# The first group's preparations in a decoder-layer kernel, in another order

### Which function is being tuned?

```python
def reference(x, positions, w_in, q_norm_g, w_uq, kv_norm_g, w_ukv, pool_w, pool_scale, w_out, ln_g, ln_b):
    # x (32, 2048, 1024) f32; w_in (1024, 2368); 4 heads of 128 + 64 (rope) columns
    h = x @ w_in
    x_q, x_kv, k_rope_raw, gate_a, u_pool, gate_b = jnp.split(h, splits, axis=-1)
    # widths 512, 256, 64, 512, 512, 512
    q = (rms_norm(x_q, q_norm_g) @ w_uq)          # 4 x (128 | 64)
    kv = (rms_norm(x_kv, kv_norm_g) @ w_ukv)      # 4 x (128 keys | 128 values)
    # rope on the 64 columns of q and on k_rope_raw; causal softmax attention
    y_a = attention(q, kv, rope(k_rope_raw)) * silu(gate_a)
    # trailing means over 2, 4, 8, 16 tokens, minus the token, per group of 128 channels
    pooled = mean_g(u_pool) - u_pool
    y_b = einsum('bsgc,gcd->bsgd', pooled, pool_w) * pool_scale * silu(gate_b)
    mix = concat([y_a, y_b]) @ w_out
    return layer_norm(alpha * x + mix, ln_g, ln_b)
```

### What does the change do?

It touches the first group, and two issue orders of loads. ScalarE makes the first group's sine table before the input chunks' evacuation, no longer after the norms. VectorE converts w_ukv ahead of the roped key, no longer behind it, and multiplies the pooling weights with their scales right after w_uq's conversion, ahead of the queries' evacuation, no longer behind them. SyncE starts the loads of w_ukv, w_uq, the pooling weights and w_ut when the fourth input-weight chunk has landed, no longer the pair after it. GpSimd issues the gate weights when the pooling weights have landed, no longer the first half of w_ut, and issues the next group's tokens ahead of w_out.

```diff
@@ sync_program
-            sp.wait_ge(d_win[4], 16)
+            sp.wait_ge(d_win[3], 16)
             sp.dma_start(out=stg_ukv, in_=w_ukv).then_inc(d_wukv, 16)
@@ pool_program
                 if n == 0:
                     add_squares(0)
-                    gp.wait_ge(d_ut[0], 16)
+                    gp.wait_ge(d_pool, 32)
                     gp.dma_start(out=w_in_bf[:, GA:GB], in_=w_in[:, GA:GB]).then_inc(d_win[6], 16)
                     gp.dma_start(out=w_in_bf[:, GB:NCH], in_=w_in[:, GB:NCH]).then_inc(d_win[7], 16)
-                    gp.wait_ge(v_wuq, 4)
-                    gp.dma_start(out=w_out_bf, in_=w_out).then_inc(d_wout, 16)
                 if n + 1 < NG:
...
+                if n == 0:
+                    gp.wait_ge(v_wuq, 4)
+                    gp.dma_start(out=w_out_bf, in_=w_out).then_inc(d_wout, 16)
@@ scalar_program
+            def sine(n):
+                act.wait_ge(v_tab, 6 * n + 6)
+                act.activation(out=tabT[:], in_=tabu[:], func=AF.Sin, scale=cols[:, 2:3]).then_inc(a_sin, 1)
+
             act.wait_ge(g_small, 2)
             act.wait_ge(d_consts, 48)
+            sine(0)
             for i in range(EARLY):
                 early_chunk(0, i)
             root_mean_squares(0)
             for n in range(NG):
                 if n > 0:
                     moments(n - 1)
-                act.wait_ge(v_tab, 6 * n + 6)
-                act.activation(out=tabT[:], in_=tabu[:], func=AF.Sin, scale=cols[:, 2:3]).then_inc(a_sin, 1)
+                    sine(n)
@@ vector_program
                 if n > 0:
                     normalise(n - 1, 1, 1)
+                else:
+                    prepare_key_value()
                 roped_key(n)
                 if n > 0:
                     finish(n - 1, 2)
-                else:
-                    prepare_key_value()
...
                 if n == 0:
                     prepare_query()
+                    prepare_pool()
                     query(n, 0)
                     rope_queries(n, 0)
                     rope_queries(n, 1)
                     for h in range(1, 4):
                         query(n, h)
-                    prepare_pool()
                     evacuate_fold()
```

### What did one profiled run look like?

One profiled execution on the slowest core, in us unless ns is written; L12 is line 12 of the kernel. 1 busy time (PEld: TensorE's weight loads), 2 busy tenths in 40 slices (PEclk: granted clock), 3 DMA queues, 4 the chain that ended last, 5 costly groups with the idle time before them and its releaser, 6 DMA issues.

```text
span 1355.4 us, 26229 instructions; the slowest of 8 cores (1353.6 to 1355.4 us)
## 1 busy us (share of the span) xinstructions
PE 1295.0 (96%) x7968; PEld 674.0 (50%) x7968; DVE 774.5 (57%) x1432; ACT 790.1 (58%) x1633; POOL 176.3 (13%) x369
## 2 busy tenths in 40 slices
PE   4589999999999999999999999999999999999996
PEld 1344454645644454554654445464564445455463
DVE  0635758275276757548248675826528675654825
ACT  2135564856754565664864556485675556566484
POOL 3002020110203011020020202011020201102010
PEclk9799999999999999999999999999999999999999
DMA  8962314022031412213024231302303232230301
GB/s 139 213 156 64 102 32 132 2 78 87 2 105 60 111 53 79 86 33 132 2 48 117 54 110 33 132 2 70 95 2 95 70 103 62 67 98 2 125 1 63
DMA packets 28646, 102.20 MB, mean 75 GB/s; under 512 B 3552, under 2 KB 3680, under 8 KB 27616
## 3 DMA queue, kind: packets, MB, share of 16 engines
q1 hardware_dynamic: 22464, 77.64, 17.2%
q0 software_dynamic: 6048, 22.87, 10.0%
HBM read 89.82 MB, written 33.55 MB: 91 GB/s over the span
## 4 chain that ended last, share of the span: by engine, by line
PE 93%; DVE 2%; issue 2%; ACT 1%; DMA 1%; POOL 1%; DVEq 0%; ACTq 0%; POOLq 0%
PE pb L340 39%; PE pb L513 17%; PE pb L434 9%; PE pb L478 8%; PE pb L476 8%; PE pb L370 6%; PE pb L360 2%; PE pb L364 2%; ACT pT L597 1%; DMA xT<-x_tr 1%; PE pb L495 1%; PE pb L329 1%; POOL pT L316 0%; PE pb L407 0%; PE pb L403 0%
## 5 line engine op out<-in xcount | busy, mean ns | idle before, releaser
L340 PE MATMUL pb<-xT,w_in_bf 128*128 128x512 bf16 x2432 | 555.4, 380 | 18.8 <-DMA xT<-x_tr 16.6
L340 PEld LDWEIGHTS pb<-xT,w_in_bf 128*128 128x128 bf16 x2432 | 235.0, 98 | 292.5 <-issue 24.2
L597 ACT ACTIVATE pT<-pb 128x512 bf16<-128x512 f32 (+3 forms) x640 | 319.2, 534 | 50.1 <-PE pb L478 33.0
L434 PE MATMUL pb<-Vaug,pT 128*128 128x129 bf16 x2176 | 228.9, 221 | 11.0 <-POOL pT L316 10.9
L434 PEld LDWEIGHTS pb<-Vaug,pT 128*128 128x128 bf16 x2176 | 169.4, 98 | 129.0 <-issue 18.7
L513 PE MATMUL pb<-w_out_bf,yT 128*128 128x512 bf16 x1024 | 226.0, 379 | 2.2 <-DVE yT L829 0.3
L476 PE MATMUL pb<-qn,Kn 128*128 128x512 bf16 (+3 forms) x640 | 222.8, 348 | 0.0
L478 PE MATMUL pb<-qr,kdup 128*128 128x512 bf16 (+3 forms) x640 | 222.2, 348 | 0.0
L316 POOL TENSOR_SCALAR_AFFINE_SELECT pT<-pT 128x128 bf16<-128x128 bf16 x256 | 77.9, 317 | 1032.4 <-ACT pT L597 1027.7
L809 DVE RECIPROCAL rs<-pb 128x2 f32<-128x2 f32 x128 | 21.7, 170 | 325.6 <-PE pb L434 321.3
L513 PEld LDWEIGHTS pb<-w_out_bf,yT 128*128 128x128 bf16 x1024 | 97.7, 97 | 120.6 <-issue 6.9
(11 more groups left out here) (92 smaller groups left out, 1125.6 us busy)
## 6 DMA issues: line engine op xcount, KB each, us to landing
xres<-x SPq DMA_DIRECT2D x64, 512.0 KB, 8.3
out<-xres SPq DMA_DIRECT2D x63, 512.0 KB, 2.7
xT<-x_tr POOLq DMA_DIRECT2D x32, 512.0 KB, 8.3
scrX<-positions SPq DMA_DIRECT2D x16, 256.0 KB, 8.9
xres<-w_ut SPq DMA_DIRECT2D x2, 1024.0 KB, 15.6
w_in_bf<-w_in POOLq DMA_DIRECT2D x2, 1024.0 KB, 14.0
w_out_bf<-w_out POOLq DMA_DIRECT2D x1, 2048.0 KB, 25.1
w_out_bf<-w_uq SPq DMA_DIRECT2D x1, 1536.0 KB, 12.7
```

The costliest lines, as they stand in the source:

```text
L340: m = pe.matmul(banks[bank][:], lhsT=w_in_bf[:, ORDER[i], kc, :], rhs=xT[:, n % 2, kc, :], start=(kc == 0), stop=(kc == 7))
L434: m = pe.matmul(banks[pb][:, g0:g0 + 129], lhsT=pT[:, step % 4, ql * 128:(ql + 1) * 128], rhs=Vaug[:, kb, h, :], start=(kb == 0 and ql % 2 ...
L597: act.activation(out=pT[:, step % 4, c0:TG], in_=banks[s % 4][:, c0:TG], func=AF.Exp, scale=SCALE).then_inc(a_exp, 1)
```

### How fast was the old version?

| what | before |
|---|---|
| time, 3 runs | 1356.14 to 1380.35 us, median 1380.06 us |
| the profiled execution | 1356.47 us, span of its slowest core 1355.4 us |
| TensorE matmul, busy | 1295.0 us (96%) |
| VectorE, busy | 774.5 us (57%) |
| ScalarE, busy | 790.1 us (58%) |
| TensorE in the first three of 40 slices (34 us each) | 4, 5, 8 tenths; 9 in nearly all later ones |
| DMA engines in the same three slices | 8, 9, 6 tenths |
| median of the load from issue to landing: w_ukv, w_uq, a half of w_ut | 6.8, 12.7, 15.6 us |

### What did the forecast say?

TensorE limits once input chunks run (96% of the span); before, it waits for VectorE's serial work. Folded chunks 11 us earlier, less 3 us for loads, about 8 us off 1356, gave 1348 us; range 1341 to 1373.

### Faster or slower?

The edit saved 0.68% of the run time.

The changed kernel takes 1346.65 us (median of 4 runs, 1345.81 to 1348.01). Its ratio to the kernel before is 0.9932, 95% interval [0.9908, 0.9956]: 9.4 us less than the 1356.04 us that is the mean of the two runs of before at 1355.93 and 1356.14.

A forecast was written before the change was run, and what follows sets the result against it.

The forecast's parts named there:

- All three terms of the sum: First group: keys some 5 us earlier, 5.46 us of waiting for the pooling product gone, 3 us charged for load order.
- an offset that did not come: Whole kernel: runs before spread from 1356.14 to 1380.35 us, so the range has to carry such an offset.
- The main cause, which the forecast named second: Ahead of the folds: pooling product (0.89 us) moves under TensorE's query work, so the 5.46 us wait goes.
- The keys' earlier start: VectorE's key work: early table and w_ukv conversion let the keys leave from about 38.5 us instead of 43.56.
- The charge for the load order: Input loads: w_ukv's early load overlaps the key/value input weights while the DMA engines are full; 3 us charged.
- The loads that now come ahead of the norms' logarithm and of the gates: ScalarE: the extra table load (1.28 us) falls into gaps.
- The folded chunks' start: First chunk using folded weights: from 71.69 us to near 60, 11 us earlier, before the 3 us charge.

The follow-up runs named there:

- the five variants: Changed kernel with load orders back 1345.91, pooling product back 1353.43, table and conversion back 1349.80, table alone back 1349.00; kernel before with pooling product moved 1350.28 us.
- the second trace of the kernel before: The kernel before, no edit, traced again: 1380.12 us in one run.

### Why was the prediction right or wrong?

The forecast was 1348 us, about 8 us off 1356, from the first group alone; the kernel takes 1346.65 us, and the ratio of 0.9932 is 9 us of 1356. Direction, place and the order of size were right. All three terms of the sum were mis-sized, and their errors ran against each other; and the upper end of the range rested on an offset that did not come.

**The main cause, which the forecast named second.** The pooling weights' product stood behind VectorE's query work, and TensorE's eight fold steps waited for it: 5.46 us idle. Moved ahead of the queries, and with nothing else changed, it brought the folded chunks (the first that use the folded weights) 6.9 us earlier and the kernel to 1350.28 us; put back behind the queries in the changed kernel, it made them 7.1 us later and the kernel 1353.43 us. So it is two thirds of the 10.3 us by which those chunks moved (from 55.04 to 44.77 us after TensorE's first input chunk, mean over the cores). The forecast took 5.46 us for it. It is worth more, as the folds, which had begun at the low clock (a granted clock of 0.50, that is 1.2 GHz) after the idle time, now follow the queries and take 7.31 us, not 9.5 to 10.1; the casts behind them become the limit.

**The keys' earlier start: the step that failed.** The forecast had the keys leave 5 us earlier, from the early sine table and the early conversion of w_ukv, and carried that to the folded chunks. With both put back in the changed kernel the query products start 5.0 us later, which is the forecast's size, but the folded chunks only 3.3 us, and the kernel takes 1349.80 us, 3.2 us more. The step that failed is that a gain on VectorE's chain would pass through the query products at full size: TensorE, early with the keys, idles longer for w_uq (5.79 us, not 2.20) and starts the queries at the low clock, so that these take 7.35 us instead of 5.34, and VectorE waits 1.31 and 1.02 us for the first of them, where it waits 0.47 and 0.17 with both put back. These 1.69 us are what is lost between 5.0 and 3.3. The low clock took a part of the gain earlier too: the roped key starts 1.7 us earlier, not the 2.4 of the forecast, as TensorE makes the key's rope chunk at the low clock on six of the eight cores (3.40 us on core 0, 1.89 in the kernel before). The windows of the changed kernel on core 0 show both, with the granted clock in the third column from the end:

```profile
33.00:34.00 1.00, 1.00 (x4) 0.40 (x3) 0.00 (x0) 0.91 (x4) 0.00 (x0) 0.50 1.24 231
...
40.00:45.00 5.00, 0.12 (x1) 0.14 (x2) 4.82 (x10) 0.42 (x1) 0.96 (x2) 0.72 1.03 238
45.00:50.00 5.00, 5.00 (x15) 1.81 (x14) 2.60 (x7) 0.00 (x0) 0.53 (x1) 0.60 1.02 179
50.00:55.00 5.00, 5.00 (x38) 3.91 (x37) 4.81 (x8) 0.00 (x0) 0.00 (x0) 1.00 1.00 166
...
46.00:47.00 1.00, 1.00 (x4) 0.33 (x3) 0.15 (x1) 0.00 (x0) 0.00 (x0) 0.50 1.05 180
...
49.00:50.00 1.00, 1.00 (x6) 0.48 (x5) 0.94 (x3) 0.00 (x0) 0.00 (x0) 1.00 1.16 205
```

**The charge for the load order: 3 us forecast, 0.9 or nothing measured.** The early issue of w_ukv was to hold up the key/value input weights. TensorE does wait for these, 0.61 to 1.54 us on five of the cores; but with the old load orders it waits 0.69 to 1.75 us on three of them, and putting the orders back brought the folded chunks only 0.94 us earlier (1345.91 us). With the sine table and the conversion at their old places and the pooling product at its new one, the load orders alone made no difference: folded chunks at 48.07 us with the new ones, 48.15 with the old. The new order does not help either: with the old one, w_ukv was converted before the key chunk was there.

**The early table removed a wait that the forecast did not see.** Before, ScalarE's first instruction was a load of its function table, 1.28 us, between the first chunk's end and its evacuation, and TensorE's third chunk waited for ScalarE behind it (0.48 us on core 0). Now the load comes with the sine, while TensorE still makes the first chunk. The loads that now come ahead of the norms' logarithm and of the gates, one more in all, are hidden, as forecast.

**The folded chunks' start.** Forecast 11 us earlier ahead of the charge and 8 with it, measured 10.3 as a mean over the cores, with VectorE's query work and casts as the limit, as forecast. Too much for the keys, too little for the pooling product and too much for the loads nearly cancelled, so it is in part luck that 1348 lies 1.4 us from the time. The time, which is that of the slowest core, fell by 9.4 us and so by less than the mean: the cores' folded chunks now start 42.5 to 45.9 us after the first chunk, before 54.6 to 55.6.

**The range and the base.** 1341 to 1373 us held the time, but its upper part was there for the 24 us by which some runs of the kernel before are longer. That offset was taken to carry over, a step that failed too: 10 of 19 timed runs of the kernel before have it, none of the four of the changed kernel, and none of the 21 of the five variants (one of them, at 1437.71 us, is longer by another amount). Whether the new order keeps it away, or chance does, was not settled. And the gain that was argued, 8 us, belongs to 1356, not to the 1380.06 us given as the median: against that median the same forecast reads as 32 us, for which no row was shown, and the measured gain is 9.4.

### What carries over to other kernels?

Where one engine prepares things in sequence, order them by which one leaves the bottleneck engine idle: a product of 0.89 us, placed behind 8 us of other work, cost 7 us. A wait that is removed can come back as a longer wait one step on, here for w_uq (5.79 us, not 2.20), and the matmuls behind it can start at the lower clock, as they did here; price a gain on the chain at the next join, not where it arises. Before a load is moved forward, see whether its consumer waits for it or for something else.

### What did the runs show of the hardware?

Behind idle stretches of about 5 to 7.5 us TensorE began at a granted clock of 0.50, that is 1.2 GHz, and the idle time was paid for twice: with the pooling product back behind the queries, 5.32 us of wait and then 9.72 instead of 7.31 us for the folds. Shorter ones did it at times: ahead of the rope chunk of the key TensorE waited 1.8 to 2.8 us for GpSimd in the changed kernel, and it made that chunk in 2.98 to 3.40 us on six cores and in 1.89 us on two.

A third value, 0.81, stood in the second trace of the kernel before on two cores of a die, from about 68 to about 230 us, and made their spans 24 us longer than those of their neighbours. The Trainium skill ("TensorE: Matmul & The Clock Gate", Part 1) describes a peak-current limiter that takes a whole die to 13/16 of the clock and holds it there while the load lasts. The value agrees (13/16 is 0.8125); the extent does not: two cores of the four had it, and it ended while TensorE stayed busy. The measurement decides.

A table load of ScalarE took 1.28 us, and the instruction behind it started 1.29 us after the load's start, with ScalarE idle ahead of the load (16.73 us) and right behind another instruction (30.17 us). The timeline of ScalarE in the changed kernel, core 0:

```profile
16.73 1.28 ACT L553 ACT_TABLE_LOAD   x1 [16.73 <-DVE tabu L629]
18.02 0.72 ACT L553 ACTIVATE tabT<-tabu,cols 128x512 f32<-128x512 f32 x1
...
29.56 0.59 ACT L525 ACTIVATE pws<-pb 128x512 bf16<-128x512 f32 x1
30.17 1.28 ACT L529 ACT_TABLE_LOAD   x1
31.46 0.60 ACT L529 ACTIVATE rinvq<-pb 128x512 f32<-128x512 f32 x1
```

The Trainium skill ("ScalarE: Activation LUTs", What ACT_TABLE_LOAD costs) states the same 1.28 us for the load and about 2.66 us for a switch with its drain. In both places here the load's own time is all that shows, and the measurement decides.
